# The last expert's rows added by TensorE, and a first gMLP product taken before its norm

**Trace summary.** One profiled execution on the slowest core, in us unless ns is written; L12 is line 12 of the kernel. 1 busy time (PEld: TensorE's weight loads), 2 busy tenths in 40 slices (PEclk: granted clock), 3 DMA queues, 4 the chain that ended last, 5 costly groups with the idle time before them and its releaser, 6 DMA issues. The chain is left out here.

```text
span 2835.7 us, 28328 instructions
## 1 busy us (share of the span) xinstructions
PE 2580.6 (91%) x10610; PEld 1817.0 (64%) x10610; DVE 1762.3 (62%) x2477; ACT 1326.1 (47%) x1827; POOL 89.8 (3%) x52
## 2 busy tenths in 40 slices
PE   6998779989997999999999999999968999989877
PEld 3443345434445777777777777777747988767656
DVE  5347855431227888888888888888864254536653
ACT  3432232220024666766666666666734352325652
POOL 0000000000001000000000000000120000000000
PEclk8998979999997999999999999999978999999988
DMA  7220100234425999999999999999982233222210
GB/s 236 89 75 30 30 15 23 89 111 134 150 95 190 357 360 361 357 364 355 365 359 360 354 366 364 353 360 368 386 300 72 96 116 90 81 91 75 63 54 32
DMA packets 208049, 575.91 MB, mean 203 GB/s; under 512 B 14841, under 2 KB 126585, under 8 KB 172641
## 3 DMA queue, kind: packets, MB, share of 16 engines
q1 hardware_dynamic: 187504, 516.56, 49.8%
q10 hardware_dynamic: 13488, 32.29, 3.1%
q0 software_dynamic: 6912, 25.17, 2.9%
HBM read 552.99 MB, written 20.99 MB: 202 GB/s over the span
## 5 line engine op out<-in xcount | busy, mean ns | idle before, releaser
L1777 DVE TENSOR_TENSOR rounded_ring<-ring,rounded 128x1024 fp32r<-128x1024 f32 x448 | 522.0, 1219 | 28.1 <-ACT rounded L1771 23.8
L1669 PE MATMUL bank<-rounded 128*128 128x512 f32 x1408 | 455.4, 405 | 3.0 <-DVE rounded L1813 3.0
L1771 ACT ACTIVATE rounded<-ring 128x1024 fp32r<-128x1024 f32 x448 | 438.6, 1061 | 1.8 <-DMA ring<-in_w_dn 1.8
L1671 PE MATMUL bank<-rounded 128*128 128x512 f32 x1408 | 435.7, 391 | 0.0
L1669 PEld LDWEIGHTS bank<-rounded 128*128 128x128 f32 x1408 | 260.7, 189 | 78.6 <-issue 19.6
L1671 PEld LDWEIGHTS bank<-rounded 128*128 128x128 f32 x1408 | 265.3, 188 | 56.6
L1777 DVE TENSOR_TENSOR rounded_end<-work,rounded 128x1024 fp32r<-128x1024 f32 x256 | 296.2, 1217 | 2.0 <-ACT rounded L1771 2.0
L1674 PE MATMUL bank<-rounded_ring,rounded 128*128 128x512 f32 x896 | 276.8, 390 | 0.0
L139 PE MATMUL bank<-h_hi,w_hi 128*128 128x512 f32 x576 | 238.6, 414 | 26.3 <-DVE y_lo L2825 13.7
L1771 ACT ACTIVATE rounded<-work 128x1024 fp32r<-128x1024 f32 x256 | 249.9, 1058 | 6.4 <-DMA work<-in_w_dn 6.4
L139 PE MATMUL bank<-h_hi,w_lo 128*128 128x512 f32 x576 | 227.5, 395 | 0.0
(11 more groups left out here) (356 smaller groups left out, 3514.3 us busy)
## 6 DMA issues: line engine op xcount, KB each, us to landing
ring<-in_w_gu SPq DMA_DIRECT2D x192, 1024.0 KB, 6.5
work<-in_w_gu SPq DMA_DIRECT2D x64, 1024.0 KB, 5.3
work<-in_w_dn SPq DMA_DIRECT2D x64, 1024.0 KB, 7.0
ring<-in_w_dn SPq DMA_DIRECT2D x64, 1024.0 KB, 6.9
ring<-in_a_w_in SPq DMA_DIRECT2D x24, 1024.0 KB, 5.3
ring<-in_w_ada SPq DMA_DIRECT2D x17, 1024.0 KB, 7.4
expert_rows<-work ACTq DMA_DIRECT2D x32, 512.0 KB, 6.3
ring<-in_w_in SPq DMA_DIRECT2D x15, 1024.0 KB, 5.3
```

What stands on the lines that cost most here:

```text
L1669: pe.matmul(bank[:, :], lo, w_hi[:, n * 512:(n + 1) * 512], start=first, stop=False)
L1671: pe.matmul(bank[:, :], hi, w_hi[:, n * 512:(n + 1) * 512], start=False, stop=False)
L1771: act.activation(e_w_hi[h % E_HALVES], w, ACT.Copy).then_inc(S["e_hi"], 1)
L1777: dve.tensor_tensor(w_lo, w, e_w_hi[h % E_HALVES].bitcast(F32), ALU.subtract).then_inc(S["e_lo"], 1)
```

**Timings so far.**

| what | before |
|---|---|
| time, median of 3 | 2840.04 us |
| profiled execution, its own time | 2837.53 us |
| its span | 2835.7 us |
| TensorE busy | 2580.6 us (91%) |
| VectorE busy | 1762.3 us (62%) |
| ScalarE busy | 1326.1 us (47%) |
| TensorE busy, 2090 to 2120 us | 6.88 of 30 us, granted clock 0.68 |
| TensorE busy, 2120 to 2147 us | 15.68 of 27 us, granted clock 0.69 |
| TensorE busy, 2147 to 2156 us | 6.28 of 9 us, granted clock 0.50 |
| TensorE busy, 2156 to 2248 us | 92.00 of 92 us, granted clock 0.98 |

**Reference program.**

```python
# end of the first block: experts, rows gathered per expert, summed per token
out = lax.map(run_block, (row_tok.reshape(n_blk, MOE_BLOCK), blk_exp))
out = out.reshape(n_rows, D) * row_gate[:, None].astype(out.dtype)
y = jax.ops.segment_sum(out, row_tok, num_segments=T + 1)[:T]
...
x = x + g_f * _moe(h, ...)
# start of the second block
h = rms_norm(x, norm_w[layer])
...
def chunked_sgu_mixer(h, w_in, ln_w, ln_b, w_s, b_s, w_out):
    z = h @ w_in
    u, v, g = jnp.split(z, 3, axis=-1)
    u = jax.nn.gelu(u)
    v = layer_norm(jax.nn.gelu(v), ln_w, ln_b)
    v = v.reshape(B, S // CHUNK, CHUNK, A_GROUPS, A_GROUP_DIM)
    w_causal = w_s * causal[None]
    s = jnp.einsum('gts,bnsgc->bntgc', w_causal, v) + b_s.T[None, None, :, :, None]
    y = u * s.reshape(B, S, A_WIDTH) * jax.nn.silu(g)
    return y @ w_out
```

**Patch.** The last expert's rows are not stored and gathered. Its choice of tokens (`pick`, with the gates as weights) is turned on TensorE, and a product with its rows `ye` starts each bank of the transposed sum; four products of `y_tok` with the identity add the other rows. Its column is cleared from the row table, so that turn k needs only the experts up to 30 - k; the adds of turn 0 move to the second block. The overflow branch gets buffers of its own. In the second block the product for v takes `xT` times the norm's weight, without the inverse root; the squares are summed between the products of the first tile, and the root is applied later, in ScalarE's Gelu for v (turned into columns by TensorE) and by a product on VectorE for u and g.

```diff
         def dve_gates(dve):
...
+            dve.tensor_copy(last_gate.unsqueeze(2), gate_1[:, :, E - 1:E]).then_inc(*dstep.up())
+            dve.memset(gate_1[:, :, E - 1:E], 0.0).then_inc(*dstep.up())
+            dve.memset(row_of[:, :, E - 1:E], 0.0).then_inc(*dstep.up())
...
             pe_turn_acted(pe, E - 1)
+            pe_last_rows(pe)
             pe_down(pe, E - 1)
...
         def act_rows_out(act, e):
...
+            if e == E - 1:
+                return
             act.wait_ge(S["ye"], 2 * e + 2)
             act.dma_start(y_dram[e * P:(e + 1) * P, :], ye[e % 2]).then_inc(S[f"ye_out{e % 2}"], 16)
+        def dve_last_pick(dve):
+            dve.wait_ge(S["acted"], E)
+            for t in range(TT):
+                dve.tensor_scalar(last_pick[:, t * P:(t + 1) * P], pick[(E - 1) % 2][:, t, :], last_gate[:, t:t + 1], None, ALU.mult
+                                  ).then_inc(last_scaled.sem, 1)
+        def pe_last_rows(pe):
+            pe.wait_ge(*last_scaled.at(TT))
+            pe.wait_ge(S["silu"], 2 * E)
+            turn(pe, psum[0], [last_pick[:, t * P:(t + 1) * P] for t in range(TT)], ident).then_inc(last_turn.sem, 1)
+        def act_last_rows(act):
+            act.wait_ge(S["a_turn"], 2 * E)
+            act.wait_ge(*last_turn.at(1))
+            act.activation(last_rows, psum[0][:, :], ACT.Copy, scale=1.0).then_inc(last_turned.sem, 1)
...
                 dve_acted(dve, e)
+                if e == E - 1:
+                    dve_last_pick(dve)
...
-                if e >= E - EK + 2:
-                    dve_add_picked(dve, E - e + 1)
-            dve_turned_acted(dve, E - 1)
+                if e == E - 1:
+                    dve_turned_acted(dve, E - 1)
+                if e > E - EK:
+                    dve_add_picked(dve, E - e)
             dve_lower(dve, down_parts(E - 1, 0, DOWN_HALVES))
-            dve_add_picked(dve, 1)
-            dve_add_picked(dve, 0)
...
         def pool_pick_rows(pool, k):
             for j in range(2):
-                pool.wait_ge(S[f"ye_out{j}"], 16 * ((E - k - j + 1) // 2))
+                pool.wait_ge(S[f"ye_out{j}"], 16 * ((E - 1 - k - j + 1) // 2))
...
-                if e >= E - EK + 1:
-                    pool_pick_rows(pool, E - e)
-            pool_pick_rows(pool, 0)
+                if e >= E - EK:
+                    pool_pick_rows(pool, E - 1 - e)
...
         def pe_gmlp(pe):
+            banks = []
             for k in range(DK):
-                turn(pe, late_bank(pe), [y_tok[:, t, k * P:(k + 1) * P] for t in range(TT)], ident).then_inc(y_turn.sem, 1)
-                if k:
-                    pe_late_square(pe, "x2", k - 1)
-            pe_late_square(pe, "x2", DK - 1)
+                while len(banks) < min(DK, max(6, k + 5)):
+                    n = len(banks)
+                    banks.append(late_bank(pe))
+                    pe.matmul(banks[n][:, :], ye[(E - 1) % 2][:, n * P:(n + 1) * P], last_rows, start=True, stop=False)
+                for t in range(TT):
+                    if k == 0:
+                        pe.wait_ge(S["added"], (EK - 2) * TT + t + 1)
+                    ins = pe.matmul(banks[k][:, t * P:(t + 1) * P], y_tok[:, t, k * P:(k + 1) * P], ident,
+                                    start=False, stop=t == TT - 1)
+                ins.then_inc(y_turn.sem, 1)
             for piece in range(8):
                 for t in range(TT):
...
+                        if piece == 0 and t == 0 and k < DK - 1:
+                            pe_late_square(pe, "x2", k)
                     ins.then_inc(tile_done.sem, 1)
+                    if piece == 0 and t == 0:
+                        pe_late_square(pe, "x2", DK - 1)
+                if piece == 0:
+                    pe.wait_ge(*rs_row.at(1))
+                    for t in range(TT):
+                        ins = pe.matmul(psum[7][:, t:t + 1], rs_y[0:1, RS["x2"] % 2, t * P:(t + 1) * P], ones[0:1, 0:1],
+                                        start=True, stop=True)
+                    ins.then_inc(rs_cols_mm.sem, 1)
...
         def act_gmlp(act):
             act_gmlp_loads(act)
+            act_split(act, V0)
             for k in range(DK):
                 act.wait_ge(*x2.at(k + 1))
+                act.activation(h_hi[:, k, :], xT[:, k, :], ACT.Copy, scale=V("norm_w_2", k)).then_inc(hs_hi.sem, 1)
                 act_square(act, SQ["x2"] + k, xT[:, k, :])
-            act_split(act, V0)
             act_rsqrt(act, RS["x2"])
-            act_normalise_split(act, 0)
             for piece in range(8):
                 act_split(act, V0 + piece + 1)
+                if piece == 0:
+                    act.wait_ge(*rs_cols_mm.at(1))
+                    act.activation(rs_cols, psum[7][:, 0:TT], ACT.Copy, scale=1.0).then_inc(*astep.up())
+                    act.wait_ge(*astep.now())
...
-                act.wait_ge(*tile_done.at(tile_end[V0 + 7] + n + 1))
-                act.activation(uT[:, n, :], late("u", n)[:, :], ACT.Gelu_apprx_tanh).then_inc(u_in.sem, 1)
+                act.wait_ge(*u_scaled.at(n + 1))
+                act.activation(uT[:, n, :], uT[:, n, :], ACT.Gelu_apprx_tanh).then_inc(u_in.sem, 1)
...
         def dve_gmlp(dve):
-            for k in range(DK):
-                dve.wait_ge(*y_turn.at(k + 1))
-                dve.scalar_tensor_tensor(out=xT[:, k, :], in0=late("y", k)[:, :], scalar=mod[:, 40 + k:41 + k],
-                                         in1=xT[:, k, :], op0=ALU.mult, op1=ALU.add).then_inc(x2.sem, 1)
+            dve_add_picked(dve, 0)
             dve_split(dve, V0)
-            y = dve_rsqrt(dve, RS["x2"], SQ["x2"] + DK, psum[6][:, :], D, EPS)
-            dve_normalise_split(dve, "norm_w_2", 0, y, 0)
+            for k in range(DK + 1):
+                if k < DK:
+                    dve.wait_ge(*y_turn.at(k + 1))
+                    dve.scalar_tensor_tensor(out=xT[:, k, :], in0=late("y", k)[:, :], scalar=mod[:, 40 + k:41 + k],
+                                             in1=xT[:, k, :], op0=ALU.mult, op1=ALU.add).then_inc(x2.sem, 1)
+                if k:
+                    dve.wait_ge(*hs_hi.at(k))
+                    dve.scalar_tensor_tensor(out=h_lo[:, k - 1, :], in0=xT[:, k - 1, :], scalar=V("norm_w_2", k - 1),
+                                             in1=h_hi[:, k - 1, :].bitcast(F32), op0=ALU.mult, op1=ALU.subtract
+                                             ).then_inc(hs_lo.sem, 1)
+            rs_x2 = dve_rsqrt(dve, RS["x2"], SQ["x2"] + DK, psum[6][:, :], D, EPS, Tally(*rs_row.at(0)))
...
             for n in range(16):
                 if n % 2 == 0:
                     dve_split(dve, U0 + n // 2 + 1)
+                dve.wait_ge(*tile_done.at(tile_end[V0 + 7] + n + 1))
+                dve.tensor_tensor(uT[:, n, :], late("u", n)[:, :], rs_x2, ALU.mult).then_inc(u_scaled.sem, 1)
                 upto(norming, 1)
...
                 sv = s_buf[n % 2]
+                dve.wait_ge(*tile_done.at(tile_end[U0 + 7] + n + 1))
+                dve.tensor_tensor(g_buf[n % 2], late("g", n)[:, :], rs_x2, ALU.mult).then_inc(g_scaled.sem, 1)
```

More of the change, by code:

```diff
@@ L376, in pe_square, with dve_rsqrt @@
             pe.matmul(bank[:, :], left, sq[:, n % 2, :], start=start, stop=stop).then_inc(S["sq_mm"], 1)
-        def dve_rsqrt(dve, i, n_squares, total, n, eps):
+        def dve_rsqrt(dve, i, n_squares, total, n, eps, done=None):
             y = rs_y[:, i % 2, :]
@@ L389, in dve_rsqrt @@
             dve.wait_ge(*dstep.now())
-            dve.tensor_tensor(y, y, rs_t[:, :], ALU.mult).then_inc(*dstep.up())
-            dve.wait_ge(*dstep.now())
+            dve.tensor_tensor(y, y, rs_t[:, :], ALU.mult).then_inc(*(done.up() if done else dstep.up()))
+            dve.wait_ge(*(done or dstep).now())
             return y
@@ L1375, in build @@
         totals = room.take(P, E)
+        last_gate = room.take(P, TT)
         over, wanted, gate_sum = room.take(P, 2), room.take(P, TT), room.take(P, TT)
@@ L1405, in build @@
         s_act, u_act, acted = room.take(P, D), room.take(P, D), room.take(P, D)
+        after_acted = room.at
         assert room.at <= SPLIT_AT, room.at
+        last_pick, last_rows = u_act[:, 0:T], acted[:, 0:T]
         split_room = Room(rounded)
@@ L1447, in pe_router_rows @@
             pe.wait_ge(S["router_in"], 16)
-            mm(pe, psum[1][:, 0:E], [(sh_dup[:, k, :], w_router[:, k, :]) for k in range(DK)]).then_inc(S["sh_turn"], 3)
+            mm(pe, psum[1][:, 0:E], [(sh_dup[:, k, :], w_router[:, k, :]) for k in range(DK)]).then_inc(S["sh_turn"], 1)
         def pe_router_tile(pe, k):
@@ L1595, in dve_gates @@
                               ).then_inc(S["gate_one"], 1)
+            dve.tensor_copy(last_gate.unsqueeze(2), gate_1[:, :, E - 1:E]).then_inc(*dstep.up())
+            dve.wait_ge(*dstep.now())
+            dve.memset(gate_1[:, :, E - 1:E], 0.0).then_inc(*dstep.up())
+            dve.memset(row_of[:, :, E - 1:E], 0.0).then_inc(*dstep.up())
```

(48 more changed lines are left out.)

**Estimate beforehand.** TensorE was taken as the limit up to the last expert's end, then a chain in which it mostly waits. 18 us less before the gapless stretch, about 3 given back, 15 us less: 2825 us, range 2817 to 2833.

**After the run.** Faster: a run takes 0.52% less time than it did.

The changed kernel takes 2825.19 us, the median of 5 runs (2819.11 to 2828.68), against 2840.04 us before. The ratio is 0.9948 with a 95% interval of 0.9936 to 0.9959, so about 15 us are gone. The profiled execution took 2828.68 us, the slowest of the five, and the one profiled of before 2837.53 us; this pair differs by 8.85 us only, so the two traces are compared stage by stage and not by their ends.

What follows compares the result with a forecast made beforehand.

Steps and rivals of the forecast that it cites:

- the 18 us that it expected ahead of the gapless stretch: From the last expert into the next block: 18 us less before TensorE runs without a gap, first tile ending at 2138.
- Root and normalisation leave the path: Second block, before the gapless stretch from 2155.7: inverse root hides under the first piece's three other tiles; TensorE gets more work.
- TensorE starts the next block at 2107: Block border: last gather lands near 2104, block ends about 2102 without waiting for adds, TensorE starts 5.4 us later, not at 2119.9.
- The products on TensorE: Start of the second block: added TensorE work of 8.5, 11.0 and 11.7 us, ending at 2115.5, 2126.5 and 2138.
- The six first products: Start of the second block: six 512 column float32 products, two at the low clock, 8.5 us, until 2115.5.
- The groups with the identity and the two late products: Second block, before the first tile: eight identity groups at about 512 columns each and two more products, 11.0 us, until 2126.5.
- 3 us given back behind the border: Second block: about 3 us lost to VectorE's 32 more scalings, a slower gate stage end and splits late after the root.
- longer tail: End of the gate stage: expected to lengthen, one of three causes sharing about 3 us given back.
- The strongest way to the other side, the low clock throughout: Second block's start: TensorE stays slow, first tile ends near 2163, 7 us late; kernel about 2850 us; no chance of its own.

**Why the prediction was right in its time and wrong in its attribution.**

The forecast was 2825 us with a range of 2817 to 2833, and the kernel took 2825.19 us. The main cause of the gain is the norm that no longer stands between the sums and the first gMLP product: that half of the change alone takes the kernel from 2839.85 to 2822.38 us, 17.5 us less. The other half, the last expert's rows added on TensorE, alone makes it 4.2 us slower (2844.06 us). The forecast took 12.9 of the 18 us that it expected ahead of the gapless stretch from an earlier start of TensorE, which the half that lost was to bring.

- **Root and normalisation leave the path: right.** Before, 21.6 us pass from the end of the last sum to the gapless stretch (2134.15 to 2155.72), in which TensorE waits or is paced. ScalarE's and VectorE's split of the first weights stands in the middle of them, 3.3 us ahead of the root (2135.56 to 2138.90); the same half of the change moved it to the front, and no run tells what that alone is worth. In the changed kernel the first tile, with the squares between its products, takes 9.98 us (2133.02 to 2143.00). The root then runs beside three more tiles, and TensorE goes on without a gap.

- **TensorE starts the next block at 2107: wrong, the step that failed.** It was taken that the remaining last gather lands near 2104, that the block need not wait for its adds and so ends near 2102, and that TensorE starts 5.4 us later, 12.9 us earlier than before. It starts at 2115.9, 4 us earlier, or 6.2 counted from the transposition of the last expert's activations, which began 2.2 us later in this execution. Two things were wrong. The last gather lands at 2109.5 and not near 2104: the issue of the first gather of its turn starts at 2090.93 (in the turn that it was compared with, 2087.95) and takes 9.58 us (5.87), and the last is issued by 2105.57 (2098.87). And the border between the two blocks goes with that landing, not with the adds: ScalarE's first instruction behind it comes 3.2 us after the landing in the traces of all six kernels, whether the last adds stand ahead of the border or behind it, and TensorE starts 6.4 to 6.7 us after the landing. Taking the adds off the path gave nothing; they were not what the border waited for. With the adds of the turn before moved behind the weight parts, the last expert's product ended 5 us earlier and the next block's last weights landed 4.3 us earlier, counted from that transposition, but TensorE's start moved by only 0.4 us. What fills the 3.2 us was not isolated.

- **The products on TensorE: right in kind, priced too high.** The six first products were put at 8.5 us, two of them at the low clock, and took 8.04, about three of them at the low clock (granted 0.50 from 2115.9 to 2121). The groups with the identity and the two late products were put at 11.0 and took 9.08; the first tile was put at 11.7 and took 9.98. A float32 product of 512 columns takes 0.86 us at the full clock in the changed kernel; the 1.10 us used for it was a square between two transpositions in the chain of before, and why it is longer there was not looked into. The 2.07 us used for the low clock was too high as well: the next square in that chain took 1.71. Together the cheaper products took back 4.1 of the 8.9 us that the late start cost.

- **The last expert's own product: overlooked.** Adds put ahead of the low weight parts make TensorE wait 3.62 us and go on at a granted clock of 0.50 until about 2097; the product ends 22.5 us after the transposition of the activations began, instead of 16.8. It costs next to nothing here: with the adds moved out of the way TensorE started the next block only 0.4 us earlier, counted from that transposition.

- **3 us given back behind the border: nearly right, for another reason.** The gate stage has no longer tail: from its first spatial product to the layer's output product it takes 99.02 us in both kernels (2340.91 to 2439.93, 2331.13 to 2430.15). All that is given back lies in the stage of u, 96.83 us against 92.53. VectorE waits 7.14 us for the load of the layer norm's offset (2.94 us before, with no scaling behind it). ScalarE now issues that load 54.3 us after the start of the stage instead of 49.1, directly behind a wait of its Gelu for VectorE's scaling. Behind VectorE's wait stands the scaling of the next tile, behind that scaling ScalarE's Gelu and its high part of the next weights, and behind that VectorE's low part. TensorE loses 2.43 us in waiting and 1.9 more behind it, where its products are recorded at 0.63 us instead of 0.39 (granted clock 0.52 from 2302.0 to 2305.5). The 1.9 do not follow each such wait: in the kernel with the adds moved behind the weight parts TensorE waited 2.45 us at this place, went on at a granted clock of 1.00, and the stage took 95.21 us. With two tiles of u scaled ahead of the waiting step it took 92.51 us. The Trainium skill says in "DVE: scalar operands, raw-bit mode, write accounting and state across instructions", section "Flops that outlive an instruction", that VectorE's queue is one in-order queue; the trace agrees: the tile of u whose products ended near 2288.7 (an estimate from 65.31 us for twelve tiles) is scaled only at 2297.93, after the 7.14 us wait.

- **The strongest way to the other side, the low clock throughout: it did not come.** The granted clock was 0.98 from 2120 to 2147 us, and TensorE had worked without a pause from 2115.9 on; before it was 0.69 there, and TensorE was busy for 15.68 of these 27 us.

So the close hit is partly luck. Counted from the transposition of the last expert's activations, the gMLP layer's output product starts 347.98 us later in the changed kernel and 359.95 before: 12.0 us less in the traces, where the sum had 15. The start was 8.9 us late, 6.7 when the later beginning of this execution is taken off; the products were 4.1 us cheaper, and the stage of u gave back 4.3 instead of 3. That makes 11.1, and 0.9 us are spread over the rest. The medians differ by 14.85 us: the two profiled executions lie 3.5 us above the median after and 2.5 us below it before, and single executions of one kernel spread by 2 to 10 us. So the agreement of 15 with 14.85 is closer than the traces can bear out. The two halves measured alone, -17.5 and +4.2 us, add up to -13.3, close to the whole.

**What to carry to other kernels.**

When two things are changed at one border, price each alone from where the limiting engine starts to where it next runs without a gap: here the half that lets TensorE start 5.8 us earlier also gave it 8 us more work ahead of the same wait, and lost. Taking a scale out of a product's input pays when the product waited for it, and its price is then mostly not the extra operation but the place of that operation in a queue: look for steps behind it, or ahead of it, that wait for a transfer. An engine's earlier end is worth nothing at a border that waits for something else: before taking work off the path there, look in several traces for the event that the border follows at a fixed distance, here the landing of the last gather and not the adds behind it.

**What the runs showed that was not expected.**

- A group of four transpositions takes 0.44 us at the full clock (2129.07 in the chain before), four products with the identity 0.89 us (2126.80 in the chain after): using products in order to add into a bank doubles the price.
- The issue of one gather is recorded with 15.74 us on GpSimd (from 2055.96 in the trace after), in a stretch in which 394 GB/s were moved on average; the quickest are recorded with 0.94 us.
